# Attention of a hybrid decoder trunk: compressed branch issued eight steps ahead, scores two ahead, projections reordered

### What is the reference?

```python
z = n @ mix_w_in[l]
zq, zkv, zg, zuv, zga, zgb = jnp.split(z, IN_SPLITS, axis=-1)
# _nsa: 8 heads of 64 in 2 key groups; 127 compressed blocks of 32 keys, one every 16
def compress(t, j):
    blk = t[:, win_idx] + pe[j][None, None, :, None, :]
    h = jax.nn.silu(jnp.einsum('bnlgd,ldf->bngf', blk, w1[j]))
    return h @ w2[j]
...
o_cmp = jnp.einsum('bsghn,bngd->bsghd', p_c, vc)          # softmax over compressed blocks
imp = jnp.einsum('bsgn,nj->bsgj', jnp.sum(p_c, axis=3), overlap)
imp = where(forced, FORCE, where(valid, imp, -FORCE))
_, sel_idx = lax.top_k(imp, top)                          # 16 of 32 blocks of 64 keys
# o_s: softmax attention over the selected blocks; o_w: over the last 512 keys
o = g[..., 0:1] * o_cmp + g[..., 1:2] * o_sel + g[..., 2:3] * o_win
...
y_b = _gmlp(zuv, gm_ln_g[l], gm_ln_b[l], gm_ws[l], gm_bs[l])
merged = sigmoid(zga) * (y_a @ proj_a[l]) + sigmoid(zgb) * (y_b @ proj_b[l])
h = h + mod[:, 1, 2] * (merged @ w_out[l])
```

### Which lines change?

- Attention's list becomes `SLOTS`: slot i holds the scores of step i+2 and then the values of step i. A row's compressed values are issued eight steps ahead of the row (two where no blocks are selected), the block mask's transpose four ahead, the finished row's transposes two steps after its end. `pT` and `yatok` have three buffers; there are still two pairs of score banks.
- The front puts four `V` units among the `kc` units, issues `rope` 0 to 3 with `V` 4 to 7, and leaves four units (`REST`) to stand behind attention's first three slots. The rotation tables are loaded in quarters, the first ahead of the last hold of `hT`.
- The compression contracts 128 rows instead of 64 (keys l and l+16 stacked, with a copy shifted by DMA) and does both groups in one matmul of 254 columns.
- The modulation of layer 1 is computed in quarters, 8 matmuls every second step. The block ranking on VectorE is four instructions shorter in a row of selected blocks.

```diff
+        for r, (g, qt) in enumerate(ROWS):
+            at = ROW0[r] - (8 if qt >= FIRST_SEL else 2)
+            PV.append(max(at, PV[-1] + 1) if r else 0)
+            QK.append(max(PV[r] - 3, PV[r - 1]) if r else -1)
+            ST.append(ROW0[r] - 4 if qt >= FIRST_SEL else None)
+            FIN.append(ROW0[r] + NROW[r] + 2)
+        for i in range(-2, LAST + 3):
+            SLOTS += [("qk", r) for r in range(32) if QK[r] == i]
+            if i + 2 <= LAST:
+                SLOTS.append(("sc", i + 2))
+            SLOTS += [("cpv", r) for r in range(32) if PV[r] == i]
+            if 0 <= i <= LAST:
+                SLOTS.append(("pv", i))
+            SLOTS += [("fin", r) for r in range(31) if FIN[r] == i]
+            SLOTS += [("st", r) for r in range(32) if ST[r] == i]
+        N_LEAD = 3
...
-        FRONT = [("kc", tb, j) for tb in range(4) for j in range(2)]
+        FRONT = [("kc", tb, j) for tb in range(3) for j in range(2)] + [("V", i) for i in range(4)] + [("kc", 3, 0), ("kc", 3, 1)]
         for n in range(4):
-            FRONT += [("rope", n), ("V", n)]
+            FRONT += [("rope", n), ("V", 4 + n)]
...
+        REST = [("V", 14), ("sp", 14), ("V", 15), ("sp", 15)]
...
# conv, TensorE
-                            for g in range(2):
-                                m = e.matmul(PS(banks[1 + g], 0, 128, 0, NCMP), lhsT=w1v[g * 64:g * 64 + 64, j, ll, :],
-                                             rhs=cmpT[g * 64:g * 64 + 64, j, ll:ll + 16 * (NCMP - 1) + 1:16], start=(ll == 0), stop=(ll == 31))
+                        for ll in range(16):
+                            m = e.matmul(PS(banks[1], 0, 128, 0, 2 * NCMP), lhsT=w1v[:, j, ll, :],
+                                         rhs=cmpX[:, j, :, ll * 129 + 1:ll * 129 + 1 + NCMP], start=(ll == 0), stop=(ll == 15))
...
# sync engine
+                    if tb == 3:
+                        e.wait_ge(*fo_mm.after((l, 0, 14, 3, 7)))
+                        e.dma_start(out=rope[:, :, 0:512], in_=rope_d[:, :, 0:512]).then_inc(*d_rope[0].mark(l))
...
-                e.dma_start(out=rope, in_=rope_d).then_inc(*d_rope.mark(l))
+                for tb in range(1, 4):
+                    cols = slice(tb * 512, (tb + 1) * 512)
+                    e.dma_start(out=rope[:, :, cols], in_=rope_d[:, :, cols]).then_inc(*d_rope[tb].mark(l))
...
+                e.wait_ge(*cmp_cp.after((l, 3, 1)))
+                for j in range(2):
+                    e.dma_start(out=cmpX[64:128, j, 0, 0:CW - 1], in_=cmpX[0:64, j, 0, 1:CW]).then_inc(*d_sh.mark((l, j, 0)))
+                    e.dma_start(out=cmpX[0:64, j, 1, 1:CW], in_=cmpX[64:128, j, 1, 0:CW - 1]).then_inc(*d_sh.mark((l, j, 1)))
...
# ScalarE, attention
-                    if i >= 2:
-                        e.wait_ge(*pv_mm.after((l, i - 2)))
-                    e.activation(out=pT[i % 2][:, 0:n * 512], in_=psum[:, i % 2 * 1024:i % 2 * 1024 + n * 512], func=AF.Exp,
+                    if i >= 3:
+                        e.wait_ge(*pv_mm.after((l, i - 3)))
+                    e.activation(out=pT[i % 3][:, 0:n * 512], in_=psum[:, i % 2 * 1024:i % 2 * 1024 + n * 512], func=AF.Exp,
                                  scale=0.125).then_inc(*ex_ok.mark((l, i)))
...
# TensorE, main program
-                front(l)
-                attention(l, rest1[l])
+                front(l, FRONT)
+                attention(l, SLOTS[:N_LEAD], [])
+                front(l, REST)
+                attention(l, SLOTS[N_LEAD:], rest1[l])
```

More of the change, by code:

```diff
@@ L139, in assemble @@
         d_stg = [beat(f"d_stg{i}", 16) for i in range(2)]
-        d_cmpw, d_cmpc, d_rope, d_er = beat("d_cmpw", 16), beat("d_cmpc", 16), beat("d_rope", 16), beat("d_er", 16)
+        d_cmpw, d_cmpc, d_er = beat("d_cmpw", 16), beat("d_cmpc", 16), beat("d_er", 16)
+        d_sh, d_rope = beat("d_sh", 16), [beat(f"d_rope{i}", 16) for i in range(4)]
         d_hout, d_hin = beat("d_hout", 16), [beat(f"d_hin{i}", 16) for i in range(4)]
@@ L210, in assemble @@
         merged = av(56 * KB, 32 * KB, BF16).rearrange("p (c t) -> p c t", c=8)
-        cmpT = av(24 * KB, 8 * KB, BF16).rearrange("p (j t) -> p j t", j=2)
-        w1v = av(40 * KB, 16 * KB, BF16).rearrange("p (j l f) -> p j l f", j=2, l=32)
+        CW = 16 * 129
+        cmpX = av(24 * KB, 8 * CW, BF16).rearrange("p (j g t) -> p j g t", j=2, g=2)
+        cmpL, cmpU = ([[cmpX[64 * a:64 * a + 64, j, g].rearrange("p (l n) -> p n l", l=16) for g in range(2)] for j in range(2)] for a in range(2))
+        w1v = av(41 * KB, 8 * KB, BF16).rearrange("p (j l f) -> p j l f", j=2, l=16)
         rope = av(56 * KB, 16 * KB, F32).rearrange("p (a t) -> p a t", a=2)
@@ L222, in assemble @@
         vtok = [av(G0 + 12 * KB + i * KB, KB, BF16) for i in range(3)]
-        ct1, ct2 = (av(G0 + 15 * KB + i * 512, 512, F32)[0:64, 0:NCMP] for i in range(2))
         rt = [av(88 * KB + i * 2 * KB, 2 * KB, F32) for i in range(4)]
+        ct1, ct2 = (t[0:64, 0:2 * NCMP].rearrange("p (g n) -> p g n", g=2) for t in rt[0:2])
         Qall = hv(0, 32 * KB).rearrange("p (g h t) -> p g h t", g=2, h=4)
@@ L294, in assemble @@
         FIRST_SEL = 8
-        MOD_ROW = 4
-        FRONT = [("kc", tb, j) for tb in range(4) for j in range(2)]
-        for n in range(4):
-            FRONT += [("rope", n), ("V", n)]
[L302 to L305, removed]
+        PV, QK, ST, FIN = [], [], [], []
+        for r, (g, qt) in enumerate(ROWS):
[4 more added lines that the diff above has]
+            FIN.append(ROW0[r] + NROW[r] + 2)
@@ new lines, in assemble @@
+        FRONT = [("kc", tb, j) for tb in range(3) for j in range(2)] + [("V", i) for i in range(4)] + [("kc", 3, 0), ("kc", 3, 1)]
+        for n in range(4):
+            FRONT += [("rope", n), ("V", 4 + n)]
+        FRONT += [("rope", 4), ("conv", 0), ("V", 8), ("comp", 0), ("rope", 5), ("conv", 1), ("V", 9), ("comp", 1)]
+        FRONT += [("rope", 6), ("V", 10), ("rope", 7), ("V", 11)]
+        for n in range(8, 12):
+            FRONT += [("rope", n), ("u", n - 8)]
+        FRONT += [("u", i) for i in range(4, 8)] + [("bt",)]
@@ L306, in assemble @@
+        fillers = [("u", i) for i in range(8, 16)]
         for tq in range(16):
-            FRONT += [("v", tq), ("u", tq + 8) if tq < 8 else ("V", tq)]
+            FRONT += [("v", tq)] + fillers[tq // 2:tq // 2 + 1] * (tq % 2)
             if tq >= 2:
                 FRONT += [("sp", tq - 2)]
-        FRONT += [("sp", 14), ("sp", 15)]
+        FRONT += [("V", 12), ("V", 13)]
+        REST = [("V", 14), ("sp", 14), ("V", 15), ("sp", 15)]
         BANKS, turn = {}, 0
         for unit in FRONT:
-            n = {"rope": 2, "conv": 3, "comp": 2}.get(unit[0], 1)
+            n = {"rope": 2, "conv": 2}.get(unit[0], 1)
@@ L314, in assemble @@
             BANKS[unit] = [(turn + i) % 6 for i in range(n)]
             turn += n
+        for i, unit in enumerate(REST):
+            BANKS[unit] = [4 + i % 2]
         def rope_unit(n):
@@ L373, in front @@
                 norm(l, 1)
[L374 to L377, removed]
+                e.wait_ge(*d_hout.after((l, 3)))
+                e.dma_start(out=w1v.rearrange("p j l f -> p (j l f)"), in_=w1_d[l]).then_inc(*d_cmpw.mark((l, 1)))
                 e.dma_start(out=w2e[:], in_=w2e_d[l]).then_inc(*d_cmpw.mark((l, 2)))
@@ L422, in select @@
                                     channel_multiplier=-16).then_inc(*csel_ok.mark((l, r)))
-                select(0)
+                free = list(range(len(later) - 3))
                 for r in range(32):
[L426 to L430, removed]
+                    while free and MOD0 + 8 * free[0] + 8 < QK[r]:
+                        ring_load(*later[free.pop(0) + 3])
+                    select(r)
+                for n in free:
+                    ring_load(*later[n + 3])
             def merge(l):
@@ L542, in mod @@
                 for fc in range(4):
[L543 to L546, removed]
+                    m = mod_chunk(sv, s * 4 + fc, fc)
                 m.then_inc(*mod_mm.mark((l, s)))
@@ L550, in mod, with mod_chunk, mod_part @@
                     leave(7, mod_ok, (l, 2))
+            def mod_chunk(sv, j, fc):
+                for kc in range(8):
+                    m = e.matmul(PS(7, 0, 128, j, j + 1), lhsT=sv[:, kc, fc * 128:(fc + 1) * 128], rhs=scb[:, kc:kc + 1],
+                                 start=(kc == 0), stop=(kc == 7))
+                return m
+            def mod_part(s, fc):
+                key = ("mod", 1, s)
+                r = filled(key)
+                sv = slot_ap(r).rearrange("p (k f) -> p k f", k=8)
+                if fc == 0:
+                    e.wait_ge(*d_slot[r % 3].after(key))
+                    if s == 0:
+                        take(7)
+                m = mod_chunk(sv, s * 4 + fc, fc)
+                if fc == 3:
+                    m.then_inc(*mod_mm.mark((1, s)))
+                    last_use(key, mod_mm.after((1, s)))
+                    if s == 17:
+                        leave(7, mod_ok, (1, 2))
```

(133 more changed lines are left out.)

106 lines of the change are left out of this document (40 added, 66 removed).

### Where does the old version spend its time?

How to read it: one execution, slowest core, us unless ns; L and a number is a source line. 1 busy time by engine, 2 the same in 40 slices (tenths; PEclk the granted TensorE clock), 3 DMA queues, 4 the chain that set the end, 5 groups by cost and what they waited for, 6 DMA issues and landing times.

```text
span 3464.3 us, 52232 instructions; the slowest of 8 cores (3453.9 to 3464.3 us)
## 1 busy us (share of the span) xinstructions
PE 3162.1 (91%) x18596; PEld 1462.8 (42%) x18596; DVE 1352.4 (39%) x2656; ACT 1120.2 (32%) x1577; POOL 285.2 (8%) x329
## 2 busy tenths in 40 slices
PE   3899998887878999999999999989777799999998
PEld 1344443444433444444444444434333344444443
DVE  2232325464443343323253231536545333531315
ACT  3301015136774233010150101412676622501014
POOL 1000002031100000000010000122100000100001
PEclk8999999889999999999999999979899999999999
DMA  7535265224613213031311213241100222313012
GB/s 173 89 54 101 42 100 165 58 39 81 109 24 107 42 32 67 13 69 19 60 31 25 49 25 61 86 110 31 29 2 2 73 63 46 55 25 61 13 37 98
DMA packets 55960, 204.93 MB, mean 59 GB/s; under 512 B 7392, under 2 KB 13856, under 8 KB 41888
## 3 DMA queue, kind: packets, MB, share of 16 engines
q0 software_dynamic: 18624, 138.11, 22.6%
q1 hardware_dynamic: 37088, 63.48, 5.6%
HBM read 308.21 MB, written 25.17 MB: 96 GB/s over the span
## 4 chain that ended last, share of the span: by engine, by line
PE 79%; DVE 7%; ACT 4%; issue 4%; DMA 4%; SPq 1%; DVEq 1%; POOL 0%; ACTq 0%; POOLq 0%
PE ps L580 34%; PE ps L601 17%; PE ps L858 6%; PE ps L623 4%; PE ps L888 3%; ACT hT L1039 3%; PE ps L788 3%; PE ps L804 2%; PE ps L630 2%; DMA arena<-c_rope 2%; PE ps L872 2%; PE ps L865 2%; PE ps L557 1%; DVE arena L1296 1%; PE ps L691 1%
## 5 line engine op out<-in xcount | busy, mean ns | idle before, releaser
L580 PE MATMUL ps<-nT,arena 128*128 128x512 bf16 x5632 | 1226.5, 380 | 17.9 <-ACT nT L939 11.9
L580 PEld LDWEIGHTS ps<-nT,arena 128*128 128x128 bf16 x5632 | 550.7, 98 | 687.5 <-issue 32.5
L960 ACT ACTIVATE arena<-ps 128x512 f32<-128x512 f32 x352 | 209.2, 597 | 1336.9 <-PE ps L580 1333.2
L1131 DVE TENSOR_TENSOR arena<-arena,ps 128x512 bf16<-128x512 f32 x352 | 241.1, 687 | 961.2 <-PE ps L580 923.4
L601 PE MATMUL ps<-arena 128*128 128x512 bf16 x2816 | 611.7, 379 | 0.0
L1039 ACT ACTIVATE hT<-ps 128x1024 bf16<-128x1024 f32 (+1 forms) x424 | 413.9, 996 | 127.8 <-PE ps L788 79.9
L601 PEld LDWEIGHTS ps<-arena 128*128 128x128 bf16 x2816 | 275.3, 98 | 331.5
L1155 DVE SCALAR_TENSOR_TENSOR hT<-ps,der,hT 128x512 f32<-128x512 f32 x384 | 287.1, 749 | 282.9 <-PE ps L601 282.9
L788 PE MATMUL ps<-hT 128*128 128x512 bf16 x824 | 281.8, 402 | 10.9 <-DVE hT L1286 10.8
L804 PE MATMUL ps<-hT 128*128 128x65 bf16 x3296 | 176.5, 197 | 99.1 <-ACT hT L1039 56.8
L804 PEld LDWEIGHTS ps<-hT 128*128 128x128 bf16 x3296 | 139.5, 100 | 281.0 <-issue 270.5
(11 more groups left out here) (130 smaller groups left out, 2001.3 us busy)
## 6 DMA issues: line engine op xcount, KB each, us to landing
arena<-ffn_w_in POOLq DMA_DIRECT2D x44, 1024.0 KB, 8.7
arena<-ada_w POOLq DMA_DIRECT2D x36, 1024.0 KB, 10.3
arena<-ffn_w_out POOLq DMA_DIRECT2D x8, 2048.0 KB, 20.0
hold<-hT SPq DMA_DIRECT2D x8, 2048.0 KB, 7.5
hT<-hold SPq DMA_DIRECT2D x8, 2048.0 KB, 19.4
arena<-mix_gab POOLq DMA_DIRECT2D x16, 768.0 KB, 7.3
hT<-xT SPq DMA_DIRECT2D x4, 2048.0 KB, 28.3
outT<-hT SPq DMA_DIRECT2D x16, 512.0 KB, 2.8
```

Source lines behind the costliest of these rows:

```text
L580: m = e.matmul(PS(b + a), lhsT=sv[:, kc, a, cc * 128:(cc + 1) * 128], rhs=N_(kc, tb), start=(kc == 0), stop=(kc == 7))
L960: e.activation(out=sab[n % 3], in_=PS(2 * (n % 3)), func=AF.Silu).then_inc(*silu_ok.mark((l, i, c, tb)))
L1131: e.tensor_tensor(out=gbuf[:, c - c0, tb * 512:(tb + 1) * 512], in0=sab[n % 3], in1=PS(2 * (n % 3) + 1), op=ALU.mult).then_inc(*g_ok.mark(k))
```

### How fast was the old version?

| | before |
|---|---|
| time, median of 3 runs | 3490.01 us (3466.71 to 3743.05) |
| the profiled execution's own time | 3465.9 us |
| its span | 3464.3 us |
| TensorE busy | 3162.1 us (91%) |
| VectorE busy | 1352.4 us (39%) |
| ScalarE busy | 1120.2 us (32%) |
| mean granted TensorE clock, by core | 0.964 to 0.968 |

### What was predicted before the run?

The prediction took the TensorE-ScalarE round trip to bound attention; 110 us there and 40 in the front sum to 150 off the profiled 3466 us. It predicted 3318 us, range 3255 to 3395, chance 0.88 of over 2% faster.

### Did it help?

New time over old: 0.997, so close to no change.

The kernel takes 3460.2 us (median of 20 runs, 3455.65 to 3989.36) against 3471.47 us for the kernel before (median of 20, 3466.71 to 3968.71): a ratio of 0.997, 95% interval 0.9962 to 0.9979. It is faster by about 10 us, where 150 were forecast. (Some runs of each kernel, 4 of the 20 after, show a lower clock on half of the cores or more and last longer; ratios are of the other runs alone, whose medians lie within 2 us of those given.) The profiled execution took 3458.93 us, with a span of 3457.4 us on core 3, the slowest. TensorE is busy 3115.5 us (90%), VectorE 1332.1, ScalarE 1184.2, which is 64 us more than before; the granted TensorE clock is 0.962 to 0.969, as before.

A forecast was written before the change was run, and what follows sets the result against it.

The forecast's parts named there:

- the round trip between TensorE and ScalarE: Attention: the two engines hand one step back and forth, which bounds the stage; scores two ahead would loosen it.
- waits for exponentials: Attention, TensorE at the values: with scores two ahead, 31.6 us should shrink to about 6.
- the waits for the block mask: Attention: with the compressed branch eight steps ahead, 10.7 us behind the ranking and 5.4 us for the transpose's copy go.
- the release of banks 4 and 5: Attention: the values' 12.1 us behind VectorE's release stay as they are, since no accumulator is added.
- the handovers of bank 6: Attention: fewer gaps there, together with fewer matmuls at the lower clock, give perhaps 13 us a layer.
- fewer matmuls would run at the lower clock: Attention: mean 406 ns against near 380 unslowed; with fewer bank 6 gaps, perhaps 13 us a layer.
- the 97 us of ScalarE idle time: Attention: ScalarE stands idle 97.4 us in layer 0, so a saving of about 55 us a layer fits inside.
- the front would save 20 us a layer: Front: rotation wait 8.9 to about 3 us, smaller waits mostly gone, compression's 15.1 us roughly halved; 40 us in all.
- The case named for failure: Front's new chain stalls TensorE and attention's bank 6 keeps it waiting: 30 of 150 us left, about 3435; not-faster chances 0.10, 0.02.
- 55 were forecast: Attention: about 42 us of removed waits plus perhaps 13 more, about 55 us a layer, 110 us in all.

### Why the forecast of 150 us was wrong

The main cause: the forecast counted the waits that the change would remove and left out the work of VectorE and ScalarE that would stand in their place. In attention TensorE's waits for ScalarE's steps fell from 31.6 to 6.9 us in the first layer, but its waits for VectorE rose from 33 to 71 us (51 to 72 in the second), and the stage kept its length (323 us before, 325 after). In the front ScalarE's copies of the compressed keys out of PSUM took 78 us over both layers instead of 9, and TensorE waited 21 us a layer for them. With the block ranking on VectorE left out and the compressed keys copied without their shuffle the kernel took 3344 us, 116 us less than the changed kernel's 3460 us. Taken out alone, the ranking was worth 71 us (a single run) and the shuffle 51 us. The ranking is needed and stood in the kernel before as well, so its 71 us are the price of VectorE's chain in the new order and not all of it was added by the change; a better place for the chain or for what it collides with gave about 25 us.

**That attention was bound by the round trip between TensorE and ScalarE, one step handed back and forth.** This is the main step that failed. The removal itself came as forecast: 6.9 us of waits for exponentials were left where 6 were forecast, and the waits for the block mask went. It was wrong to take the waits that ended last for the only bound. VectorE's chain for a compressed row, about 4.1 us of instructions that each wait for the last, was not a term of the sum at all, and with its larger part left out attention took 293 us in place of 325.

**That the release of banks 4 and 5 would stay at 12 us a layer.** It rose to 29.9 us, because the eight-step lead puts the compressed chain on the boundary between two rows, where VectorE, which goes through its instructions in order, is also to empty those banks and finish the row before. In the trace TensorE waited 4.56 us at such a place, with VectorE in the ranking for most of it; with the compressed branch put back to its old place the wait was 17.1 us. The 12 us were also the first layer's alone: in the second the same wait was 24.2 us before the change and 30.9 after.

**That the handovers of bank 6 would get shorter.** They got longer: 28.3 us at the finished row's transposes (4.4 before), 12.6 us at the compressed scores (1.0 before). The row's end asks for the bank two steps into the next row, while the importance sums still read it. With those transposes moved three steps back and nothing else, that wait fell to 3.7 us, 8.4 us came back at the mask's transpose, and the time fell by 25 us. With the whole compressed branch put back to its old place the time fell by 24 us. So the lead of eight steps, with the finished row two steps into the next, costs more than it brings; with the finished row later it brings no more than the old place.

**That fewer matmuls would run at the lower clock.** With the handovers of bank 6 this was given 13 us a layer. More ran at it: TensorE stood idle longer (86 us of attention's first layer on core 3, 73 before), and the score matmuls took 406 to 417 ns on average, by core, where they had taken 400 to 403. The granted clock of attention's second layer was 0.88 to 0.91 against 0.92 to 0.94 before. With the ranking left out they took 390 to 399 ns.

**That the 97 us of ScalarE idle time leave room.** Right, and it stayed unused: 96.7 us after. The idea that ScalarE's exponentials are the bound fell, since the time dropped by 71 us with the exponentials untouched.

**That the front would save 20 us a layer.** The mechanism was right, and more was to be had: with plain copies the front took 162 us against 191 before, some 3 us of it through work moved into attention. What was left out of the sum was the copies that write the new layout for the compression: two of 2.44 us in place of one of 0.59, eight pairs a layer, 39 us of ScalarE time at the point where TensorE and the first rotation need it. The trace agrees that it pays: 2.44 us with every element in a line of its own, 0.60 us when the same copy wrote runs of 64 bytes. The size of a line no run here shows.

**The case named for failure.** The forecast's own rival, at 3435 us, had the front's new chain (store of the hidden state, shifted copies, compression) stall TensorE and bank 6 keep it waiting in attention. Bank 6 was right. In the front the place was right and the cause was not: TensorE's 21 us were for ScalarE's copies ahead of that chain. It left 10 us of the 150, not 30.

**What is left.** With both paybacks out, 3344 us are still 26 us over the forecast of 3318 (the sum itself, 150 off 3466, gives 3316), and that with the ranking's work left out. Attention then lasted 291.6 us in the first layer (722.0 to 1013.6), 32 us less than before the change where 55 were forecast; TensorE still waited 19.8 us there at the values, nearly all for VectorE at banks 4 and 5, where the forecast had 12. How much of the rest is the clock and how much the remaining handovers was not tried.

### What carries over to other kernels?

When a change takes away the wait that ends last, look for the chain that ran in its shadow: add up what the third engine does per row, in order and with its own waits, and lay it over the new schedule, above all where a lead moves it onto another of its duties. Work issued earlier stands in front of something else on the engine that does it: here the compressed chain stood in front of the release of banks 4 and 5, at 4.56 us a time at worst. Read the waits in every repetition of a stage: 12 us in the first layer were 24 in the second. Where a change alters an access pattern, price the instruction anew: the same ScalarE copy, walked so that its writes run over 64 bytes, was four times as fast and worth 48 us.

### What did the runs show of the hardware?

A ScalarE copy of 64x512 float32 out of PSUM to bfloat16 took 592 ns with both sides in order, 2441 ns with the elements written 258 bytes apart, and 603 ns with reads 64 bytes apart and writes in runs of 64 bytes. So these strided writes made the copy four times as long, and these strided reads from PSUM cost next to nothing. A copy of 64 partitions took as long as one of 128 (592 against 588 ns), so splitting a copy into two halves of the partitions doubled its time.
